# Decoder layer on eight cores: the first four weight blocks multiplied two by two, behind single chunks of x

## What was changed

The five ranges of chunks give way to single chunks of x and six pieces of weights. The first two blocks come as halves (128 x 512) and the next two whole (128 x 1024). `FIRST_STEPS` is the order in which they are loaded and split. The two pieces issued by ScalarE's queue are now the first halves of blocks 0 and 1. TensorE multiplies blocks 0 and 1 by each chunk of x as it comes, then block 2 by all eight chunks, and then block 3. The number of bytes and of matmuls stays the same.

```diff
-CHUNKS = [(0, 1), (1, 2), (2, 4), (4, 6), (6, 8)]
+FIRST_PIECES = [(0, 0, 512), (1, 0, 512), (0, 512, 1024), (1, 512, 1024), (2, 0, 1024), (3, 0, 1024)]
+FIRST_STEPS = ["x0", "w0", "w1", "x1", "x2", "x3", "w2", "w3", "x4", "x5", "x6", "x7", "w4", "w5"]
...
-        def first_blocks(eng, i):
-
-            cols = slice(CHUNKS[i][0] * P, CHUNKS[i][1] * P)
-            eng.dma_start(RAW_FIRST[:, :, cols], weights[0:FIRST, :, cols].rearrange("n p c -> p n c")
-                          ).then_inc(first_in[i], 16)
+        def first_piece(t, i):
+            n, c, c_end = FIRST_PIECES[i]
+            return t[:, n, c:c_end]
+
+        def load_piece(eng, i):
+            n, c, c_end = FIRST_PIECES[i]
+            eng.dma_start(first_piece(RAW_FIRST, i), weights[n, :, c:c_end]).then_inc(first_in[i], 16)
...
-            for i, (k, k_end) in enumerate(CHUNKS):
-                sp.dma_start(xstage[:, k:k_end, :], xk[:, k:k_end, :]).then_inc(x_in[i], 16)
-                if i >= 2:
-                    first_blocks(sp, i)
+            for piece in FIRST_STEPS:
+                i = int(piece[1])
+                if piece[0] == "x":
+                    sp.dma_start(xstage[:, i, :], xk[:, i, :]).then_inc(x_in[i], 16)
+                elif i >= 2:
+                    load_piece(sp, i)
...
             for i in range(2):
-                first_blocks(act, i)
+                load_piece(act, i)
...
-            for i, (k, k_end) in enumerate(CHUNKS):
-                cols = slice(k * P, k_end * P)
-                act.wait_ge(x_in[i], 16)
-                copy(xhi[:, k:k_end, :], xstage[:, k:k_end, :]).then_inc(x_hi, 1)
-                act.wait_ge(first_in[i], 16)
-                copy(HI_FIRST[:, :, cols], RAW_FIRST[:, :, cols]).then_inc(first_hi, 1)
+            for piece in FIRST_STEPS:
+                i = int(piece[1])
+                if piece[0] == "x":
+                    act.wait_ge(x_in[i], 16)
+                    copy(xhi[:, i, :], xstage[:, i, :]).then_inc(x_hi, 1)
+                else:
+                    act.wait_ge(first_in[i], 16)
+                    copy(first_piece(HI_FIRST, i), first_piece(RAW_FIRST, i)).then_inc(first_hi, 1)
...
-            for i, (k, k_end) in enumerate(CHUNKS):
-                pe.wait_ge(x_lo, i + 1)
-                pe.wait_ge(first_lo, i + 1)
-                for n in range(FIRST):
-                    for kk in range(k, k_end):
-                        ins = feature_part(n, kk, n, (xhi, xlo))
-                    if k_end == KD:
-                        ins.then_inc(w_used, 1)
+            for k in range(KD):
+                for n in range(2):
+                    pe.wait_ge(x_lo, k + 1)
+                    pe.wait_ge(first_lo, 2 * (k // 4) + n + 1)
+                    ins = feature_part(n, k, n, (xhi, xlo))
+                    if k == KD - 1:
+                        ins.then_inc(w_used, 1)
+            for n in range(2, FIRST):
+                pe.wait_ge(first_lo, n + 3)
+                for k in range(KD):
+                    ins = feature_part(n, k, n, (xhi, xlo))
+                ins.then_inc(w_used, 1)
```

More of the change, by code:

```diff
@@ L445, in layer_program @@
         w_hi, w_lo_pool, w_lo_vec, w_used = sem("w_hi"), sem("w_lo_pool"), sem("w_lo_vec"), sem("w_used")
-        x_in = [sem(f"x_in{i}") for i in range(len(CHUNKS))]
+        x_in = [sem(f"x_in{i}") for i in range(KD)]
         xt_in = [sem(f"xt_in{t}") for t in range(NT)]
@@ L452, in layer_program @@
         x_hi, x_lo, zeroed = sem("x_hi"), sem("x_lo"), sem("zeroed")
-        first_in = [sem(f"first_in{i}") for i in range(len(CHUNKS))]
+        first_in = [sem(f"first_in{i}") for i in range(len(FIRST_PIECES))]
         first_hi, first_lo = sem("first_hi"), sem("first_lo")
@@ L1051, in hidden @@
                                                    ALU.mult, ALU.mult).then_inc(h_done, 1)
-            for i, (k, k_end) in enumerate(CHUNKS):
[L1054 to L1058, removed]
+            for piece in FIRST_STEPS:
+                i = int(piece[1])
+                if piece[0] == "x":
+                    dve.wait_ge(x_hi, i + 1)
+                    rest(xlo[:, i, :], xstage[:, i, :], xhi[:, i, :]).then_inc(x_lo, 1)
+                else:
+                    dve.wait_ge(first_hi, i + 1)
+                    rest(first_piece(LO_FIRST, i), first_piece(RAW_FIRST, i), first_piece(HI_FIRST, i)).then_inc(first_lo, 1)
             combo_sums()
```

## The computation

```python
def swiglu_ffn(x, w_in, w_down):
    a, b = jnp.split(x @ w_in, 2, axis=-1)
    return (jax.nn.silu(a) * b) @ w_down

def reference(x, mem, positions, ln1_g, ln1_b, ffn1_w_in, ffn1_w_down, ...):
    for l in range(DEPTH):
        x = layer_norm(DEEPNORM_ALPHA * x + 0.5 * swiglu_ffn(x, ffn1_w_in[l], ffn1_w_down[l]),
                       ln1_g[l], ln1_b[l])
        mix = hybrid_mixer(x, mem, positions, ...)
        x = layer_norm(DEEPNORM_ALPHA * x + mix, ln2_g[l], ln2_b[l])
        x = layer_norm(DEEPNORM_ALPHA * x + 0.5 * swiglu_ffn(x, ffn2_w_in[l], ffn2_w_down[l]),
                       ln3_g[l], ln3_b[l])
    return x
```

## The kernel as it stood

| what | value |
|---|---|
| time, median of 2 runs | 622.89 us (622.46 to 623.32) |
| profiled execution | 623.71 us, span of its slowest core 622.2 us |
| TensorE busy | 601.7 us (97%) |
| VectorE busy | 311.5 us (50%) |
| ScalarE busy | 241.9 us (39%) |
| chain that ended last | TensorE 92%, DMA 2%, VectorE 2%, issue 2% |
| TensorE waits for the low parts of the first blocks | 2.4 us in two waits |

### Its profile

One profiled execution on the slowest core, in us unless ns is written; L12 is line 12 of the kernel. 1 busy time (PEld: TensorE's weight loads), 2 busy tenths in 40 slices (PEclk: granted clock), 3 DMA queues, 4 the chain that ended last, 5 costly groups with the idle time before them and its releaser, 6 DMA issues.

```text
span 622.2 us, 10339 instructions; the slowest of 8 cores (608.4 to 622.2 us)
## 1 busy us (share of the span) xinstructions
PE 601.7 (97%) x3619; PEld 464.2 (75%) x3619; DVE 311.5 (50%) x459; ACT 241.9 (39%) x361; POOL 61.4 (10%) x45
## 2 busy tenths in 40 slices
PE   7999999999999999999999999989999998799995
PEld 5889999999999999888888875566448775233331
DVE  3788877788788987211111167468531341300001
ACT  4546455445555555542333312367333342010010
POOL 0000000000000000364444420001200000100000
PEclk9999999999999999999999999999999999888887
DMA  7781334343242324399931216995799998999960
GB/s 229 253 285 50 103 103 133 106 131 107 70 136 82 124 99 133 105 312 344 260 103 35 97 39 187 296 339 153 224 332 334 321 313 281 303 327 327 339 213 17
DMA packets 38369, 120.43 MB, mean 194 GB/s; under 512 B 4784, under 2 KB 8512, under 8 KB 38320
## 3 DMA queue, kind: packets, MB, share of 16 engines
q1 hardware_dynamic: 36240, 116.72, 58.2%
q0 software_dynamic: 944, 2.40, 1.6%
q10 hardware_dynamic: 1136, 0.66, 0.4%
HBM read 118.96 MB, written 0.26 MB: 192 GB/s over the span
## 4 chain that ended last, share of the span: by engine, by line
PE 92%; DMA 2%; DVE 2%; issue 2%; ACT 1%; POOL 0%; SPq 0%; DVEq 0%; ACTq 0%; POOLq 0%
PE ps L1395 30%; PE ps L1451 19%; PE ps L1342 18%; PE ps L1324 13%; PE ps L1591 4%; PE ps L1381 2%; DMA raw_first<-weights 2%; PE ps L1352 2%; PE ps L1619 1%; DMA Kmla<-kpe_and_forget 1%; PE ps L1629 1%; PE ps L1458 1%; PE ps L1660 1%; PE ps L1576 0%; POOL wlo_s L614 0%
## 5 line engine op out<-in xcount | busy, mean ns | idle before, releaser
L1395 PE MATMUL ps<-T_hi,whi 128*128 128x256 f32 x304 | 86.0, 283 | 0.0
L1395 PE MATMUL ps<-T_lo,whi 128*128 128x256 f32 x304 | 86.0, 283 | 0.0
L658 ACT ACTIVATE whi<-raw_s 128x1024 fp32r<-128x1024 f32 x53 | 56.0, 1058 | 31.5 <-PE ps L1395 22.9
L1395 PE MATMUL ps<-xhi,whi 128*128 128x256 f32 x228 | 64.6, 283 | 0.2 <-DVE h L1033 0.2
L1395 PE MATMUL ps<-xlo,whi 128*128 128x256 f32 x228 | 64.5, 283 | 0.0
L1395 PE MATMUL ps<-xhi,wlo_s 128*128 128x256 f32 x216 | 61.1, 283 | 0.0
L941 DVE TENSOR_TENSOR wlo_s<-raw_s,whi 128x1024 fp32r<-128x1024 f32 x42 | 51.3, 1223 | 17.1 <-ACT whi L658 15.5
L1395 PEld LDWEIGHTS ps<-T_hi,whi 128*128 128x128 f32 x304 | 58.4, 192 | 0.0
L1395 PEld LDWEIGHTS ps<-T_lo,whi 128*128 128x128 f32 x304 | 58.4, 192 | 0.0
L951 DVE TENSOR_TENSOR hlo<-h,hhi 128x512 fp32r<-128x512 f32 x22 | 16.0, 728 | 82.6 <-ACT hhi L674 82.6
L1451 PE MATMUL ps<-whi,hhi 128*128 128x512 f32 x176 | 54.6, 391 | 0.7 <-DVE wlo_s L941 0.4
(11 more groups left out here) (360 smaller groups left out, 1203.3 us busy)
## 6 DMA issues: line engine op xcount, KB each, us to landing
raw_s<-weights SPq DMA_DIRECT2D x78, 512.0 KB, 5.7
raw_e<-weights SPq DMA_DIRECT2D x30, 512.0 KB, 13.2
raw_r<-weights SPq DMA_DIRECT2D x24, 512.0 KB, 13.0
raw_x<-weights SPq DMA_DIRECT2D x14, 512.0 KB, 11.8
raw_q<-weights SPq DMA_DIRECT2D x13, 512.0 KB, 16.0
raw_a<-weights SPq DMA_DIRECT2D x9, 512.0 KB, 18.9
raw_h<-weights SPq DMA_DIRECT2D x8, 512.0 KB, 4.2
raw_a<-weights SPq DMA_DIRECT2D x10, 384.0 KB, 13.4
```

The source lines that it names most:

```text
L658: nc.scalar.activation(parts_of(n)[0][:], RAW[raw_place[n]][:], ACT.Copy).then_inc(w_hi, 1)
L1395: ins = mm(zone(bank), w_k, xp[:, k, :], start=fresh and k == 0 and i == 0, stop=k == KD // 2 - 1 and i == 2, skip_group_check=not fresh)
```

## Measured

New time over old: 1.0063, so slower.

The changed kernel takes 627.57 us (median of 11 runs, 626.77 to 628.51) against 623.98 us of the kernel before (median of 10 runs). The ratio is 1.0063, with a 95% interval of 1.0046 to 1.008. It is slower by 0.6%, or 3.6 to 3.9 us, where 621.0 us was forecast. The profiled execution took 627.56 us, and core 5, its slowest as before, has a span of 626.0 us against 622.2. Some runs in the sessions of the experiments were disturbed (640 us and more, of the kernel before too); the ratios leave them out.

A forecast was written before the change was run, and what follows sets the result against it. TensorE was taken to bound the kernel: an earlier start (1.2 us) and a vanished stall (0.90 to 1.05 us) give about 2.2 us, less 0.3 for short stalls, so 1.9 us earlier. Forecast 621.0 us, range 619.5 to 623.2.

The forecast's parts named there:

- TensorE is the bound: Whole kernel: TensorE's chain runs unbroken from 14.73 us, 120 matmuls at 0.229 us; the end moves by the same 1.9 us.
- The first weight piece, in long rows, lands near 5.3 us and TensorE starts near 6.9: Kernel start: piece landing at 6.53 us comes near 5.3, copy to matmul takes 1.57 us, saving 1.2 us.
- A chunk of x feeds six matmuls, 1.37 us, and lands in 0.85 us at 308 GB/s: First four blocks: each 0.26 MB chunk of x lands in 0.85 us, while its six matmuls take 1.37 us.
- 0.3 us for short stalls: First four blocks: 0.3 us taken off the gain of about 2.2 us, leaving 1.9 us.
- Every matmul takes 0.229 us: TensorE's chain: 120 matmuls in 27.46 us at 0.229 us each; the same pace priced the changed start.
- TensorE reaches x's fifth chunk at 12.4 us: First four blocks: 24 matmuls after 6.9 us; the chunk, behind 2.1 MB, lands near 10.9 and is split by 12.4.
- the old stall of 0.90 us: First four blocks: wait for low parts of the weights' third piece; 0.90 to 1.05 us goes, with little margin.
- The other side, 623.5 us by chunks of x that come too late: First four blocks: at 200 GB/s x's eighth chunk lands near 18, is ready at 19.4; 54 matmuls then end at 31.8.

## Review

### Why the prediction was wrong

The main cause is the start, up to about 11 us: TensorE waits longer for its first data, and behind these waits its clock falls. On the slowest core, behind the first chunk of x and the first piece of weights (half of one block), TensorE has only 3 matmuls, 0.69 us, where the kernel before had 12, 2.75 us, while the next weight piece comes no earlier: its copy begins at 9.41 us against 9.08, and in the mean of the cores at 9.36 against 8.99. TensorE idles 2.59 us there, and behind the idle stretch its clock falls to 1.2 GHz. On three other cores (1, 2 and 4) the long wait is the one ahead of the first real matmul, 2.8 to 3.4 us, because x's first chunk comes late, and the clock falls as well. With the loads and the order of the first two chunks alone put back, and the rest of the change kept, the ratio to the kernel before was 0.998 (0.9963 to 0.9997) instead of 1.0063 (1.0046 to 1.008).

The sum on the slowest core: waits 0.48 + 2.59 = 3.07 us against 1.49 + 0.90 = 2.39, so 0.68 us more. The warm-up on zeros ended 0.36 us later (6.97 against 6.61). The clock cost 33.56 - 141 x 0.229 = 1.27 us. Together that is 2.31 us, and the first six weight blocks were done 2.35 us later (44.54 against 42.19). In the mean of the cores it is 2.30 us, measured at the start of a long run of 732 matmuls (163.58 to 165.88): the waits grew by 0.9 us, and the slow matmuls cost about 1.5 us more than before. So more than half of the loss is the clock, and the rest is waiting.

Point by point:

- *TensorE is the bound, 0.229 us per matmul, and what the first stage gains or loses is carried to the end.* Right for most of the kernel: the 2.35 us at the end of the sixth block were still 2.35 us at 401 us. By 465 us they had become 3.30.
- *The first weight piece, in long rows, lands near 5.3 us and TensorE starts near 6.9.* This failed too. On the slowest core the copy began at 5.81 and the first matmul at 7.46, so 0.64 us was won instead of 1.2. In the mean of the cores the first matmul came 1.15 us later (8.41 against 7.25). The weight piece wasn't the reason: on seven of eight cores its copy followed that of x's first chunk without a wait, so it had landed by then. It is x's first chunk, which the forecast left at its old time, that came late: its copy began at 6.18 us instead of 4.42 in the mean, and at 5.28 instead of 4.60 on the slowest core.
- *A chunk of x feeds six matmuls, 1.37 us, and lands in 0.85 us at 308 GB/s, with 0.3 us for short stalls.* This is the step that failed most. It priced the steady state, and the loss lies ahead of it. Six matmuls per chunk need both blocks' halves, and the second half was given no landing time at all. The rate was taken from 8 to 14 us, while from 5 to 7 us the slowest core moved 154 GB/s (162 before). The 0.3 us for short stalls stood against one stall of 2.59 us.
- *Every matmul takes 0.229 us, so the clock stays at full speed.* The second half was not said but taken for granted. The clock fell on 7 of 8 cores. With three matmuls on zeros put behind the first three real ones, and nothing else changed, a core that began on the second weight piece as late (11.06 us) did the 141 matmuls behind in 32.16 us, and the ratio fell to 1.0023 (1.001 to 1.0037). The Trainium skill ("TensorE: Matmul & The Clock Gate", section "Part 1: The HAM clock gate") says that "the default state is throttled, and activity releases the throttle". The traces agree: on the slowest core the matmuls were 0.43 us apart right behind the 2.59 us of idling and 0.23 us apart 3 us later. On the same core of the kernel with the added zeros, the six matmuls on zeros at the very start took 5.46 us, 0.91 each, and the three behind real ones 1.46, 0.49 each; the clock column reads 1.00 at the very start too, so there only the lengths show it.
- *TensorE reaches x's fifth chunk at 12.4 us, just as it is ready, so the old stall of 0.90 us goes.* The stall went, but not by this reckoning. The 2.1 MB are what lies ahead of that chunk; with its own 0.26 MB the same rate gives 11.7 us for the landing and 13.2 for the split. On the slowest core the split was done near 14.5 us, and TensorE, late itself, needed it only near 17.2. No wait is left there after 10.98 us.
- *The other side, 623.5 us by chunks of x that come too late.* Another mechanism than the one that came. On the slowest core x's chunks behind the first were on time. It is real on a few cores: one core of the changed kernel waited 0.70 us for such a chunk, and one with the three added matmuls on zeros 2.39 us, where 196 GB/s moved from 8 to 14 us.

Three ways out of the explanation were tried. Holding back x's third chunk and all loads behind it until the first half of the second weight block had landed brought that half at 7.3 instead of 9.36 us, so the transfers under way beside it account for about 2 us of its delay. But then little moved for a while (26 GB/s from 7 to 9 us on one core, where the changed kernel had 233), x's later chunks came late, and the kernel stayed at 1.0067 (1.0043 to 1.0091). Multiplying the first weight block by two chunks of x before the second block gave nothing in the stage (165.82 against 165.88 us), since x's second chunk landed no earlier than the second block's first half on seven of eight cores. Eight matmuls on zeros in the warm-up and three behind the first real ones kept the clock on 7 of 8 cores, but its two times, 626.37 and 627.52 us, are too few to tell what that gives.

Still open is the rest of the 3.8 us between the two profiled spans. From the end of the first six blocks to a run of 96 matmuls near 465 us the slowest core loses another 0.95 us: the granted clock is 0.97 from 400 to 450 us, where the kernel before has 1.00. In the profiles this happened on 7 of 8 cores of the changed kernel and on none before, but on 21 of 40 in five further variants, among them 5 of 8 with the start put back, which was no slower than the kernel before. So it comes and goes, and whether the change makes it likelier isn't shown. The last 0.5 us lie behind 540 us, 0.34 of them in one run of 96 matmuls there (26.47 against 26.13 us), with no cause shown. Why x's first chunk comes 1.8 us later wasn't isolated either. It goes with the loads: its copy begins at 6.0 to 6.3 us in the mean of the cores in the three variants that keep the changed loads, at 5.19 with the later loads held back, and at 4.50 with the first two weight pieces put back. With these put back the order of the matmuls went back too, so how the loss divides between late data and too little work behind the first pieces is known on single cores only, not by a run.

### What to carry to other kernels

At the start of a kernel, price each piece by the work that it releases until the next one lands, from the time at which that next piece does land, and not by the rate of the steady state. A cut that leaves fewer matmuls behind the first piece can cost more than finer chunks bring. And a wait ahead of matmuls has to be priced with the clock behind it: here 2.6 us of idling cost another 1.3 us.

### What the runs showed of the hardware

- The first microseconds of loading are slow in both kernels: 151 to 152 GB/s over the first 8 us on the slowest core (105 to 212 on the eight cores of the two), against 291 to 347 from 8 to 20 us. Long rows in the weight pieces did not raise it: the mean of the cores is 145 GB/s before and 139 changed.
- In the changed kernel the clock fell on the seven cores whose longest wait was 1.8 to 3.4 us, and not on the one whose waits were 0.7 to 0.9 us. Where it was 1.8 us, another of 1.68 us stood just ahead, with three matmuls between. In the kernel before, a wait of 2.36 us brought it down on one core and one of 2.16 us did not on another, so the length of the wait alone doesn't decide it.
- What the fall costs differs: 1.3 us on the slowest core, and up to 35.08 - 32.29 = 2.8 us on the core where the clock came back latest.
- Late in the kernel, from 560 to 600 us, the granted clock was 0.81 on two cores and 1.00 on six, in both profiles. It was 0.81 on four, six, eight, six and eight cores in the five further ones. In the five profiles that have both kinds of core, those with 0.81 have spans of 619.6 us or more and the others 617.5 us or less.
